# Loads, squares and keys in another order, and the first norm's weights spread over the partitions by TensorE

## The diff under test

The norm's gain is loaded as one row of 1024 numbers, in two halves, and TensorE multiplies each half with a column of ones in float32, into two banks of `ps`; ScalarE and VectorE copy one half each into `gbc`. In the first block, TensorE takes the first half of three forget projections ahead of the rest, and values two heads by two tiles at a time; the copies of the first keys go from ScalarE to VectorE. Tiles 12 and 13 are loaded behind the DMA transposes of tiles 10 and 11 and no longer at the start of the next block. The squares `osq` and `csq` wait for the product that reads their buffer rather than for the step behind it, and some stand at other places in ScalarE's order. Scans, norms and inverses of VectorE's first block and a few operations of the other blocks change places.

```diff
-    ng_d = nc.dram_tensor("ng", [128, D], F32, kind="ExternalInput").ap()
+    ng_d = nc.dram_tensor("ng", [1, D], F32, kind="ExternalInput").ap()
...
             load_x(0)
-            sp.dma_start(out=gbc[:], in_=ng_d).then_inc(d_gbc, 16)
+            for hf in range(2):
+                sp.dma_start(out=(rso, rsc)[hf][0:1, :], in_=ng_d[:, hf * 512:(hf + 1) * 512]).then_inc(d_gbc, 16)
...
                 if j + 2 < NB:
-                    for i in range(4):
+                    for i in range(0 if j == 0 else 2, 4):
                         load_x(4 * j + 8 + i)
...
                         transpose_x(4 * j + 8 + i)
+                        if j == 0 and i >= 2:
+                            load_x(10 + i)
...
             pe.wait_ge(v_ini, 3)
-            warm(16)
+            warm(8)
+            pe.wait_ge(d_gbc, 32)
+            pe.wait_ge(v_one, 1)
+            for hf in range(2):
+                bank, _ = ps.put(("g", 0, hf))
+                pe.matmul(bank[:], Tst[0][0:1, 0:128], (rso, rsc)[hf][0:1, :], start=True,
+                          stop=True).then_inc(ps.full, 1)
             pe.wait_ge(d_cb, 16)
-            for t in range(4):
+            for t in range(3):
                 transposes(t)
-                warm((8, 4, 2, 0)[t])
-            first_forget(0)
-            first_forget(1)
-            for h in range(1, 4):
-                inproj(0, GF, h)
+                warm((8, 4, 0)[t])
+            first_forget(0, 0)
+            transposes(3)
+            first_forget(1, 0)
+            first_forget(2, 0)
+            for h in range(3):
+                first_forget(h, 1)
+            inproj(0, GF, 3)
...
                 if 4 * j + i:
-                    act.wait_ge(a_ors, 4 * j + i)
+                    act.wait_ge(sx.full, sx.get(("so", (4 * j + i - 1) // 4, (i - 1) % 4))[1])
                 act.activation(out=osq[:], in_=bank[:], func=AF.Square).then_inc(a_osq, 1)
...
             rstd_x(0)
+            bank, full = ps.get(("g", 0, 0))
+            act.wait_ge(ps.full, full)
+            act.copy(out=gbc[:, 0:512], in_=bank[:]).then_inc(a_g, 1)
             square_x(1)
...
+            tanh_f(0, 0)
+            tanh_f(0, 1)
             square_x(4)
-            tanh_f(0, 0)
+            tanh_f(0, 2)
             square_x(5)
-            for h in range(1, 4):
-                tanh_f(0, h)
+            tanh_f(0, 3)
...
                     tanh_f(j + 1, i)
-                    if j == 0 and i:
-                        first_k(i - 1)
...
                 square_y(j, 1)
+                square_o(j, 2)
                 exps(j + 1, 3)
+                rstd_o(j, 2)
                 if j == 0:
                     square_x(8)
-                square_o(j, 2)
+                copy_u(j, 2)
+                rstd_c(j, 1)
                 if j == 0:
                     square_x(9)
-                rstd_o(j, 2)
-                copy_u(j, 2)
-                rstd_c(j, 1)
...
             state(4 * j + 3)
+            square_o(j, 3)
             rstd_c(j, 2)
             rstd_o(j, 2)
-            square_o(j, 3)
...
-            dve.wait_ge(d_gbc, 16)
+            bank, full = ps.get(("g", 0, 1))
+            dve.wait_ge(ps.full, full)
+            dve.tensor_copy(out=gbc[:, 512:D], in_=bank[:]).then_inc(v_g, 1)
+            dve.wait_ge(v_g, 1)
+            dve.wait_ge(a_g, 1)
             normalise(0)
...
             scan(0, 1)
+            scan(0, 2)
+            k_inverse(0, 0)
             normalise(6)
-            k_inverse(0, 0)
+            normalise(7)
             q_decayed(0, 0)
-            normalise(7)
-            scan(0, 2)
+            scan(0, 3)
```

More of the change, by code:

```diff
@@ L147, in build_nc @@
             sem("a_tanh"), sem("a_v"), sem("a_ln"), sem("a_en"), sem("a_dec"), sem("a_ep"))
-        a_kt, a_R, a_u, a_z, a_ssq2 = sem("a_kt"), sem("a_R"), sem("a_u"), sem("a_z"), sem("a_ssq2")
+        a_R, a_u, a_z, a_ssq2 = sem("a_R"), sem("a_u"), sem("a_z"), sem("a_ssq2")
         a_osq, a_oln, a_ors = sem("a_osq"), sem("a_oln"), sem("a_ors")
         a_csq, a_cln, a_crs = sem("a_csq"), sem("a_cln"), sem("a_crs")
-        v_hT = sem("v_hT")
+        a_g, v_g, v_one = sem("a_g"), sem("v_g"), sem("v_one")
+        v_hT, v_kt = sem("v_hT"), sem("v_kt")
         v_ini, v_pd, v_xn, v_scan, v_ends, v_fix, v_kinv, v_q = (
@@ L213, in read @@
             kind, j, i = key
+            if kind == "g":
+                return (a_g, v_g)[i], 1
             n = 4 * j + i + 1
@@ L223, in read @@
             return {GF: a_tanh, GV: a_v, GQ: v_q, GU: a_u, GGC: v_cu, GGB: v_y, "sc": v_scm, "o": v_on,
-                    "so": a_ors, "sc2": a_crs, "k": a_kt}[kind], n
+                    "so": a_ors, "sc2": a_crs, "k": v_kt}[kind], n
         def sp_program(sp):
@@ L303, in transposes, with first_forget @@
                 ins.then_inc(ring.full, 1)
-            def first_forget(hf):
+            def first_forget(h, hf):
                 if hf == 0:
-                    bank, prev = ps.put((GF, 0, 0))
-                    pe.wait_ge(d_wp[0], 16)
+                    bank, prev = ps.put((GF, 0, h))
+                    pe.wait_ge(d_wp[h], 16)
                 else:
-                    bank, _ = ps.get((GF, 0, 0))
+                    bank, _ = ps.get((GF, 0, h))
                 for t in (2 * hf, 2 * hf + 1):
@@ L315, in first_forget @@
                 for k in range(8):
-                    ins = pe.matmul(bank[:, ts], wp[:, 0, k, :], hT[0][:, k, ts], start=(k == 0), stop=(k == 7))
+                    ins = pe.matmul(bank[:, ts], wp[:, h, k, :], hT[0][:, k, ts], start=(k == 0), stop=(k == 7))
                 if hf:
@@ L339, in inproj, with first_values @@
                 ins.then_inc(ring.full, 1)
-            def first_values(h):
-                bank, prev = ps.put((GV, 0, h))
+            def first_values(n):
+                bank, prev = ps.put((GV, 0, n))
                 if prev:
                     pe.wait_ge(*read(prev))
+                h = n // 2 * 2
                 pe.wait_ge(d_wp[4 + h], 16)
-                for i in range(4):
+                pe.wait_ge(d_wp[5 + h], 16)
+                for i in range(2):
+                    t = n % 2 * 2 + i
                     for k in range(8):
-                        ins = pe.matmul(bank[:, i * 128:(i + 1) * 128], hT[0][:, k, i * 128:(i + 1) * 128],
-                                        wp[:, 4 + h, k, :], start=(k == 0), stop=(k == 7))
+                        ins = pe.matmul(bank[:, i * 256:(i + 1) * 256].rearrange("p (h c) -> p h c", h=2),
+                                        hT[0][:, k, t * 128:(t + 1) * 128],
+                                        wp[:, 4 + h:6 + h, k, :], start=(k == 0), stop=(k == 7))
                 ins.then_inc(ps.full, 1)
@@ L393, in update @@
                 if j == 0:
-                    pe.wait_ge(a_kt, i + 1)
+                    pe.wait_ge(v_kt, i + 1)
                 elif i == 0:
@@ L483, in pe_program @@
             transposes(5)
-            for h in range(1, 4):
-                first_values(h)
+            first_values(1)
+            first_values(2)
+            first_values(3)
             inproj(0, GQ, 0)
@@ L655, in copy_hT @@
                          in_=src.rearrange("p (q t) -> p q t", q=8)).then_inc(a_hT, 1)
[L657 to L660, removed]
             def tanh_f(j, h):
@@ L667, in tanh_f, with first_v @@
                 act.activation(out=tt[:, h, :], in_=bank[:], func=AF.Tanh, scale=0.5).then_inc(a_tanh, 1)
-            def first_v(h):
-                bank, full = ps.get((GV, 0, h))
+            def first_v(n):
+                bank, full = ps.get((GV, 0, n))
                 act.wait_ge(ps.full, full)
-                act.copy(out=vbf[0][:, :, h * 128:(h + 1) * 128],
-                         in_=bank[:].rearrange("p (i c) -> p i c", i=4)).then_inc(a_v, 1)
+                act.copy(out=vbf[0][:, n % 2 * 2:n % 2 * 2 + 2, n // 2 * 256:(n // 2 + 1) * 256],
+                         in_=bank[:].rearrange("p (i c) -> p i c", i=2)).then_inc(a_v, 1)
             def copy_v(j, i):
@@ L742, in square_y @@
                 if 4 * j + c:
-                    act.wait_ge(a_crs, 4 * j + c)
+                    act.wait_ge(tr.full, tr.get(("sc2", (4 * j + c - 1) // 4, (c - 1) % 4))[1])
                 act.activation(out=csq[:], in_=yconv[c], func=AF.Square).then_inc(a_csq, 1)
@@ L785, in act_program @@
             act.activation(out=pd[:, 24:25], in_=epsb[:], func=AF.Tanh).then_inc(a_tab, 1)
+            tanh_f(0, 0)
+            tanh_f(0, 1)
             square_x(4)
-            tanh_f(0, 0)
+            tanh_f(0, 2)
             square_x(5)
-            for h in range(1, 4):
-                tanh_f(0, h)
+            tanh_f(0, 3)
             for h in range(4):
                 log_f(0, h)
+            first_v(0)
+            first_v(1)
+            exps(0, 0)
             square_x(6)
-            first_v(0)
-            exps(0, 0)
-            first_v(1)
+            first_v(2)
             square_x(7)
```

(30 more changed lines are left out.)

## The program it belongs to

```python
B, S, D, HEADS, CHUNK = 8, 2048, 1024, 4, 64
def reference(x, norm_gain, w_in, lb_logits, conv_w, hg, cg, w_out, final_norm_gain):
    lower_bounds = cumsum(softmax(lb_logits, axis=0), axis=0)
    h = rmsnorm(x, norm_gain[0])                       # over the 1024 of a row
    q, f_logit, i_in, z_a, u, gate_b, gate_c, z_b = split(h @ w_in[0], 8)   # 512 columns each
    f = lb + (1 - lb) * sigmoid(f_logit);  log_f = log(f);  k = 1 - f
    # per head and chunk: b = cumsum(log_f), q*exp(b), k*exp(-b), causal scores,
    # S_t = diag(f_t) S_{t-1} + k_t v_t^T,  o_t = S_t^T q_t
    o_a = hgrn2_chunkwise(q, log_f, k, i_in)
    o_a = grouped_rmsnorm(o_a, hg, 4) * silu(z_a)
    y_b = gate_b * causal_depthwise_conv(gate_c * u, conv_w[0])    # width 3
    o_b = grouped_rmsnorm(y_b, cg, 8) * silu(z_b)
    x = x + concatenate([o_a, o_b]) @ w_out[0]
    return rmsnorm(x, final_norm_gain)
```

## The kernel as it stood

| | us |
|---|---|
| kernel before, median of 3 runs (range) | 353.49 (353.38 to 354.84) |
| the profiled execution's own time | 353.3 |
| its span, slowest core (all cores 347.9 to 351.8) | 351.8 |
| TensorE busy (matmuls) | 316.7 (90%) |
| VectorE busy | 236.4 (67%) |
| ScalarE busy | 218.7 (62%) |
| DMA engines' busy share, 0 to 60 us | about 1.0 |
| bytes moved in the window 6 to 9 us | 240 GB/s |
| granted TensorE clock 137.0 to 144.6, 144.6 to 152.0 | 0.79, 0.75 |
| granted TensorE clock 306 to 320, 320 to 323 | 0.96, 0.61 |
| eight matmuls of line 358 or of line 337 at clock 1.00 | 1.89 |

### Its profile

How to read it: one execution, slowest core, us unless ns; L and a number is a source line. 1 busy time by engine, 2 the same in 40 slices (tenths; PEclk the granted TensorE clock), 3 DMA queues, 4 the chain that set the end, 5 groups by cost and what they waited for, 6 DMA issues and landing times.

```text
span 351.8 us, 6360 instructions; the slowest of 8 cores (347.9 to 351.8 us)
## 1 busy us (share of the span) xinstructions
PE 316.7 (90%) x1782; PEld 155.4 (44%) x1782; DVE 236.4 (67%) x403; ACT 218.7 (62%) x423; POOL 41.0 (12%) x97
## 2 busy tenths in 40 slices
PE   5588988997989996599899999999899999997992
PEld 2248544443434442254444444554444445542441
DVE  3636845796976650799877484889875477984565
ACT  3668878869574330985866334895666234768565
POOL 8351100001010210200010021000000011000004
PEclk9999999999999999699999999999999999998998
DMA  7999999998464856300040764000133231600114
GB/s 169 229 229 222 176 178 204 196 181 144 101 140 129 149 201 178 120 2 2 0 121 6 186 171 180 0 2 2 49 72 96 84 121 60 237 5 0 61 61 179
DMA packets 25233, 40.85 MB, mean 116 GB/s; under 512 B 16240, under 2 KB 16368, under 8 KB 24432
## 3 DMA queue, kind: packets, MB, share of 16 engines
q1 hardware_dynamic: 21168, 25.96, 25.2%
q0 software_dynamic: 3744, 14.22, 21.9%
q10 hardware_dynamic: 288, 0.28, 0.2%
HBM read 38.94 MB, written 8.39 MB: 135 GB/s over the span
## 4 chain that ended last, share of the span: by engine, by line
PE 65%; DVE 9%; issue 8%; DMA 7%; ACT 6%; POOL 2%; POOLq 1%; DVEq 0%; ACTq 0%; SPq 0%
PE ps L337 37%; PE ps L441 11%; PE ps L358 5%; DMA mixT<-x 5%; PE ps L458 3%; PE ps L349 2%; DMA xa<-x 2%; DVE xn L925 1%; PE sx L383 1%; ACT Rbf L711 1%; PE tr L433 1%; ACT em L697 1%; PE sx L426 1%; DVE Tst L995 1%; ACT sa L598 1%
## 5 line engine op out<-in xcount | busy, mean ns | idle before, releaser
L337 PE MATMUL ps<-hT,wg 128*128 128x512 bf16 x624 | 143.6, 381 | 0.5 <-ACT sa L768 0.2
L337 PEld LDWEIGHTS ps<-hT,wg 128*128 128x128 bf16 x624 | 60.1, 98 | 69.3 <-issue 4.0
L337 PE MATMUL ps<-hT,wp 128*128 128x512 bf16 x248 | 56.5, 379 | 1.2 <-ACT hT L654 1.2
L441 PE MATMUL ps<-wout,mixT 128*128 128x512 bf16 (+1 forms) x200 | 42.1, 370 | 0.0
L337 PEld LDWEIGHTS ps<-hT,wp 128*128 128x128 bf16 x248 | 23.8, 98 | 28.6 <-issue 1.7
L441 PEld LDWEIGHTS ps<-wout,mixT 128*128 128x128 bf16 x200 | 19.6, 98 | 22.1
L768 ACT ACTIVATE sa<-ps 128x512 f32<-128x512 f32 x30 | 17.5, 598 | 15.4 <-PE ps L337 11.9
L358 PE MATMUL ps<-wp,hT 128*128 128x512 bf16 x96 | 24.3, 399 | 0.0
L598 ACT ACTIVATE sa<-xa 128x1024 bf16<-128x1024 f32 x12 | 12.6, 1053 | 18.0 <-DMA xa<-x 16.0
L925 DVE SCALAR_TENSOR_TENSOR xn<-xa,rstd,gbc 128x1024 bf16<-128x1024 f32 x8 | 10.2, 1281 | 18.5 <-POOL rstd L1259 12.1
L711 ACT ACTIVATE Rbf<-Tst,dec 128x128 bf16<-128x128 f32 x60 | 19.2, 395 | 1.4 <-DVE Tst L995 1.4
(11 more groups left out here) (157 smaller groups left out, 504.2 us busy)
## 6 DMA issues: line engine op xcount, KB each, us to landing
wg<-w_g POOLq DMA_DIRECT2D x5, 1024.0 KB, 43.4
xa<-x SPq DMA_DIRECT2D x9, 512.0 KB, 5.4
bb<-x SPq DMA_DIRECT2D x8, 512.0 KB, 3.8
on<-x SPq DMA_DIRECT2D x8, 512.0 KB, 4.2
out<-on SPq DMA_DIRECT2D x8, 512.0 KB, 3.0
out<-bb SPq DMA_DIRECT2D x7, 512.0 KB, 2.6
wp<-w_p POOLq DMA_DIRECT2D x12, 256.0 KB, 19.3
wout<-w_out POOLq DMA_DIRECT2D x1, 2048.0 KB, 68.6
```

The source lines that it names most:

```text
L337: ins = pe.matmul(bank[:], w, hT[j % 2][:, k, :], start=(k == 0), stop=(k == 7))
L441: ins = pe.matmul(bank[:, 0:b - a], mixT[:, k, i * 128:(i + 1) * 128], wout[:, k, a:b], start=(n == 0), stop=(n == 7))
```

## Measured

Change in run time: -4.5%.

| | us |
|---|---|
| kernel after, median of 4 runs (range) | 338.06 (337.80 to 338.72) |
| kernel before, same chip, median of 4 runs | 354.16 |
| ratio (95% interval) | 0.9548 (0.9517 to 0.9580) |
| span of the slowest core, before and after | 351.8, 336.6 |
| TensorE busy, before and after | 316.7 (90%), 318.3 (95%) |

What follows compares the result with a forecast made beforehand. TensorE was taken to bound the kernel. Gains of 8.9 (loads), 5 (squares) and 2 us (start and short gaps) sum to 15.9, less about 1 us of new small waits: 338.5 us, range 333.5 to 344.5.

Steps and rivals of the forecast that it cites:

- TensorE bounds the kernel: Whole kernel: TensorE is busy 316.7 of 351.8 us, so what counts is which of its gaps the change closes.
- The early loads: Second block: loads of tiles 12 and 13 issued at about 117 and 120 us remove 7.3 + 1.6 = 8.9 us.
- The forecast's way to end slower: Early loads delay the next block's hT transposes, gap returns at 126 us, start loses a microsecond: 356 us; chance slower 0.02.
- The squares of head outputs put ahead of other work in ScalarE's order: TensorE's waits of 2.54 us at 85 and 2.31 at 319: moving both squares ahead gives 2.3 and 2.7, 5 us.
- the one on the last block: Wait of 2.31 us at 319 and slow matmuls, 3.14 for 1.89: moving the square ahead gives 2.7 us.
- The start: Kernel start: 508 KB less gain to load, 2.1 us at about 240 GB/s, counted as 1.5 us, plus 0.5 for short gaps.
- short gaps: Reordered first block: gaps of 1.2 to 1.3 us for copies of hT and keys, counted as 0.5 us gain.
- the wait for products and copies: First norm waits for two float32 products and two copies out of PSUM, perhaps 0.5 us, hidden behind the transfers.
- About 1 us of new small waits: Place not given: less about 1 us of new small waits, taken off the summed gain of 15.9 us.

Runs made afterwards that it cites:

- its repeat: The changed kernel run again unaltered, as the measure for three follow-up kernels on the same chip: 338.09 us, ratio 0.9528 to the kernel before.

## Review

### Why the prediction was right, and where it was not

The main cause of the 16.1 us is the place of two loads on SyncE's queue. The loads of x tiles 12 and 13 had stood behind the four stores of the first block and were issued from 132.9 us on, so that TensorE stood 7.3 us on the slowest core. Issued at 113 and 116 us they were there in time. With these two loads alone put back, the changed kernel took 345.47 us and not 338.09: they are 7.4 of the 16.1 us, the largest part.

The forecast said 338.5 us, and 338.06 was measured. Step by step:

- TensorE bounds the kernel, so that its gaps are what the change can win: right. It was busy for 316.7 us before and 318.3 after, in a span 15.2 us shorter.
- The early loads were forecast to give 8.9 us, 7.3 of waiting and 1.6 of slow matmuls behind it. The mechanism was right, the size 1.5 us too large: the loads put back cost 7.4. It was read from the slowest core; over all eight cores the stretch from the first scores of the second block to its first update shrank from 15.75 to 8.02 us in the mean, 7.7 us. The forecast's way to end slower, that the early loads hold up the transposes behind them and the gap returns, did not come: TensorE on the slowest core ran from 124.7 to 137.7 us with 0.1 us of idle time in all. TensorE: Matmul & The Clock Gate, a page of the Trainium skill, says in its Part 1, "What's actually happening", that "the default state is throttled, and activity releases the throttle". By that rule, the trace agrees: before the change the granted clock was 0.79 during the gap and 0.75 behind it, where eight matmuls took 3.50 us for 1.89, and with no gap it stayed at full speed.
- The squares of head outputs put ahead of other work in ScalarE's order were forecast to give 2.3 us in the first block and 2.7 in the last, 5 together. The sum was nearly right and its parts were not. In the first block the wait of 2.5 us went, and the same move, which is made in every block but the last, also took out waits of 1.2 us in blocks 1 and 2, which the forecast had not counted. With the squares put back these waits returned as 2.60, 1.14 and 1.50 us, 5.2 together.
- The step that failed is the one on the last block: "Both squares move ahead of work that nobody waits for so soon." There the square was moved in front of two inverse roots that were ready, while its own operand was not: ScalarE, which runs its instructions in order, stood 1.69 us, the square of the fourth convolution output came late, and TensorE waited 2.07 us for that one and ran the next sixteen matmuls at 2.72 and 2.79 us for eight, where eight take 1.89. With this square alone put back the kernel took 334.50 us on another chip, 3.6 us less by the times and 2.5 by the ratios to the kernel before; in the traces the last block, up to its first output projection, was 3.1 to 3.3 us shorter in the mean of the cores. The Perfetto Trace Analysis page of the Trainium skill, "Tensor Engine Instruction", says that the scalar, vector and GpSimd engines are strict first in, first out; the idle 1.69 us with four ready operations behind it agree. What kept the last block from getting slower is a line of the diff that the forecast did not price: VectorE's norm of the second convolution output moved ahead of the taps. Before, ScalarE stood 2.28 us for it. With both the norm and the square put back the kernel took 338.12 us, so the norm's move gives 3.6 us, and the square's move takes about 3 of them. In place of the 2.7 us that were forecast the last block gained 0.3 (18.9 to 18.6 us on the slowest cores).
- The start was forecast to give 2 us: 1.5 from the smaller load, as the second x tile comes sooner, and 0.5 from short gaps, with the wait for products and copies at perhaps 0.5 us, hidden behind the transfers. No row stood behind that 0.5. The size was right: the first scores began 2.3 us earlier in the mean of the eight cores (54.4 to 52.1). The way was not. The second tile's square did begin 1.1 us earlier in the mean, but the first norm began 2.0 us later on the slowest core (10.62 for 8.58), the second tile's transposes 1.1 us later in the mean and the fifth tile's 0.5 us later. What was won came behind them, where TensorE's waits of 1.34, 1.20 and 1.15 us shrank to 0.72 and 0.68. With the gain loaded as a full tile again, without products, the kernel took 1.3 us more: the fifth tile's transposes began 0.6 us later in the mean, and the sixteen matmuls behind them took 2.88 to 3.58 us on six of eight cores, with the row 1.91 on all. What is left of the 2.3 us, about 1, goes to the new order of the first block by subtraction only; no run put that order back by itself.
- About 1 us of new small waits was taken off, and one of that size is there: TensorE stands 1.8 us for the fifth tile on every core, where it had stood 0.7 in the mean. ScalarE now takes this tile's square behind two of the forget gates' tanh, with no wait for a transfer. In the first block a wait for a copy of keys went from 1.15 to 0.68 us, and one for a square of the third convolution output, 0.85 us on four cores before, is 1.1 on all eight.

The parts, 7.4 us timed for the loads, and read from traces 5.2 for the squares in the blocks, 0.3 in the last block and 2.3 at the start, make 15.2 of the 16.1 us. That the time came out as forecast is partly luck: the waits of blocks 1 and 2, a gain that was missed, made up for the 2.4 us that did not come in the last block.

### What to carry to other kernels

Where a load stands on a queue in front of which stores must finish, read when it is issued, not how long it takes: moving two loads ahead of the stores, with not a byte less, was almost half of the gain here. In an engine that works in order, an operation is moved forward only as far as its operand is ready; look at what ended the wait of the neighbours before moving it, and price each move in the diff by itself, since two of them may cancel. And a gap read on the slowest core alone can promise too much, here 8.9 us for 7.4: take the mean over the cores beside it.

### What the runs showed of the hardware that was not expected

- At the start, eight matmuls of 128x512 took 3.57 us, and eight more, after TensorE had stood 2.54 us, took 3.62, as long as in the slow stretches later (3.50 and 3.62). Yet the granted clock is given as 1.00 for all windows up to 25 us. So there the slow matmuls show in their own durations and not in the column of the clock.
- A float32 product of one row (1x128 by 1x512) took 2.07 us for the first half of the gain and 1.91 for the second, each recorded as two instructions of 1.06 to 1.22 us. That was between the slow matmuls of the start; where matmuls ran at full speed it wasn't measured.
- The wait of about 2.1 us in the last block didn't bring the clock down on every core. In the profiled executions of the changed kernel and of its repeat, 3 of 16 cores kept 1.00 from 303 to 309 us, with 15 or 16 matmuls in the first 3 us, where most others had 9 or 10 at a clock of 0.50 to 0.62. The two groups of eight behind the wait took 1.89 us each there, and 5.3 to 5.5 us together on the other 13. In the repeat the one core that kept it had the shortest span, 332.3 us against 334.9 to 336.9.
